# Router front inside the row projections, a shorter slot chain and resident value weights in a two-layer MoE decoder step

## What was changed

Seven edits in one:

1. A class `RouteFront` holds the router's front. `stage_project` and `stage_merge` call it tile by tile: ACT squares h, takes the root and copies two half tiles of transposes; DVE makes variance, reciprocal and the normed rows (one operation instead of two); PE transposes h itself and not the normed rows. norm_ffn is multiplied into the router's weights by GpSimd and 1/rms into the operation that adds the bias. PSUM: `po_py` has two buffers instead of three, `mg_tp` one instead of two.
2. The short tile stands at the eighth place of nine. Its high and low parts lie side by side in one 128-column operand, so 32 matmuls do instead of 48; ACT copies the lower half of the product (`lower`) and DVE adds twice.
3. `stage_route` keeps the chain alone. The prefix is a scan, one-hots are built by five large operations, the 18 matmuls run in three pieces, gates are made behind the slot table. The last tile's normed rows are made inside the chain and stored behind the three expert-weight loads. GpSimd's low parts go to DVE in `stage_experts`; the next two weight loads go to that stage's SP.
4. `stage_experts` gathers straight into `e_xg` after the transposes of the block before; `e_xn` and the copy go.
5. At the end of the first layer's experts w_v is loaded, split and kept (`wv_high`, `wv_low`).
6. `stage_values` makes both halves of a tile's values in one pass, the first tile in two half transposes.
7. Constants are loaded once, in `stage_load`, by two further DMAs.

The diff, cut to its core:

```diff
 class RouteFront:
...
+    def logits(self, pe, n):
+        last = n == TILES - 1
+        if n == 0:
+            pe.wait_ge(self.scaled, 1)
+        pe.wait_ge(self.xt_ok, 2 * n + (1 if last else 2))
+        after(pe, self.bias_ok, n)
...
+    def store(self, sp, n):
+        t = self.order[n]
+        sp.wait_ge(self.rows_ok, n + 1)
+        sp.dma_start(self.A["s_rows"][t * P:(t + 1) * P, :], self.rows[:, n % 2, :]).then_inc(self.stored[n % 2], 16)
...
 def stage_project
-    py = [c.ps(f"py{u}", [P, 2, 512]) for u in range(3)]
+    py = [c.ps(f"py{u}", [P, 2, 512]) for u in range(2)]
+    ORDER = list(range(TILES - 2)) + [TILES - 1, TILES - 2]
...
+            for n in range(TILES):
+                project(n, 0)
+                if n >= 2:
+                    F.logits(pe, n - 2)
+                if n >= 1:
+                    F.transposes(pe, n - 1, 0, added)
+                project(n, 1)
+                if n >= 1:
+                    F.transposes(pe, n - 1, 1, added)
+            F.logits(pe, TILES - 2)
+            for part in range(2):
+                F.transposes(pe, TILES - 1, part, added)
+            F.logits(pe, TILES - 1)
...
 def stage_route, sync
             for m in range(3):
                 sp.dma_start(R.raw[m][:, :, :], expert_weights(A, layer, m)[0]).then_inc(R.raw_ready[m], 16)
+            F.store(sp, T - 1)
+            for u in range(2):
+                sp.wait_ge(F.stored[u], 16 * ((T + 1 - u) // 2))
...
 def stage_experts, gpsimd
-            gather(1, xn)
             with pool.Fori(1, MBLK + 1) as b:
                 with pool.If(b <= last + 1):
-                    pool.wait_ge(gathered, b * 16 + 16)
+                    pool.tensor_copy(idx[:, :], R.slot_tok[:, bass.ds(b, 1)]).then_inc(index_ok, 1)
+                    pool.wait_ge(index_ok, b + ONE)
                     pool.wait_ge(xt_ps, b + ONE)
                     pool.sem_inc(passed, 1)
-                    pool.tensor_copy(xg[:, :], xn[:, :]).then_inc(xg_ok, 1)
-                    pool.wait_ge(xg_ok, b + 1 + ONE)
-                    gather(b + 1, xn)
+                    gather(b, idx[:, 0:1])
+                    pool.wait_ge(gathered, b * 16 + 16)
+                    pool.sem_inc(xg_ok, 1)
...
 def stage_experts, scalar
+                next_high(0)
+                rows(last)
+                next_high(1)
...
 def stage_values, tensor
             transposes(0)
             for t in range(TILES):
+                values(2 * t)
                 if t + 1 < TILES:
                     transposes(t + 1)
-                values(t)
-            for t in range(TILES):
-                values(TILES + t)
+                values(2 * t + 1)
...
 def stage_merge, vector
+            maxima(0)
+            weights(0)
             merge(0)
+            maxima(1)
+            weights(1)
+            low_part(0)
             merge(1)
-            low_part(0)
```

1058 lines of the change are left out of this document (604 added, 454 removed).

## The computation

```
h = x
layer 0: h = h + (B * conv3(C * hid)) @ w_out        # [C, B, hid] = split(rmsnorm(h) @ w_in)
         h = h + moe(rmsnorm(h, norm_ffn[0]))
layer 1: k, v = split(rmsnorm(h, norm_kv) @ w_kv); k = rope(k)
         q = rope(rmsnorm(h, norm_mix[1]) @ w_q); three groups of dilated window attention,
         o = outputs of the groups weighted by softmax of their denominators
         h = h + o @ w_o
         h = h + moe(rmsnorm(h, norm_ffn[1]))
y = rmsnorm(h, norm_final)

moe(t): group = argmax(softmax(t @ wg + bg))         # 4 groups
        le = (t @ we + be)[group]                    # 4 experts in the group, top 2
        gate = p(group) * p(expert) / sum of the two
        out += gate * ((silu(t @ w1[e]) * (t @ w3[e])) @ w2[e])    # 16 experts, 1024 -> 512 -> 1024
```

## Where the time went without the edit

| | |
|---|---|
| time, median of 3 runs | 2592.0 us (2591.37 to 2593.44) |
| the profiled execution's own time | 2587.16 us |
| its span | 2584.9 us |
| TensorE busy | 2270.1 us, 88% |
| VectorE busy | 1326.6 us, 51% |
| ScalarE busy | 956.7 us, 37% |
| GpSimd busy | 559.2 us, 22% |
| DMA | 427.45 MB, 165 GB/s in the mean |

### Its profile

How to read it: one execution, slowest core, us unless ns; L and a number is a source line. 1 busy time by engine, 2 the same in 40 slices (tenths; PEclk the granted TensorE clock), 3 DMA queues, 4 the chain that set the end, 5 groups by cost and what they waited for, 6 DMA issues and landing times. The chain is left out here.

```text
span 2584.9 us, 35767 instructions
## 1 busy us (share of the span) xinstructions
PE 2270.1 (88%) x12124; PEld 1984.7 (77%) x12125; DVE 1326.6 (51%) x1849; ACT 956.7 (37%) x1429; POOL 559.2 (22%) x309
## 2 busy tenths in 40 slices
PE   5999979659999996689999999994985899999980
PEld 4999967648888885478999999993765688888860
DVE  4445341555566851523555455544856455666545
ACT  4111121215456751320444444444112254565532
POOL 3423120222122220212222222112002221222213
PEclk8999989569999998799999999997995899999995
DMA  3111020527688965624234343446315355888556
GB/s 145 50 49 49 24 87 0 215 66 281 223 299 306 389 239 158 209 83 141 63 114 119 109 126 118 118 105 237 126 56 203 122 210 221 299 305 311 214 201 223
DMA packets 212777, 427.45 MB, mean 165 GB/s; under 512 B 34512, under 2 KB 87760, under 8 KB 209104
## 3 DMA queue, kind: packets, MB, share of 16 engines
q1 hardware_dynamic: 191920, 351.75, 39.2%
q0 software_dynamic: 12992, 47.19, 5.5%
q10 hardware_dynamic: 7776, 27.34, 2.6%
HBM read 351.25 MB, written 85.48 MB: 169 GB/s over the span
## 5 line engine op out<-in xcount | busy, mean ns | idle before, releaser
L1053 DVE TENSOR_TENSOR raw_low_w<-raw_w,raw_high_w 128x2048 fp32r<-128x2048 f32 x120 | 271.2, 2302 | 16.9 <-ACT raw_high_w L992 13.4
L1646 PE MATMUL hd_pj<-lb_xh,la_wh 128*128 128x384 f32 (+1 forms) x768 | 270.5, 352 | 6.0 <-PEq L1277 3.5
L1646 PE MATMUL hd_pj<-lb_xh,la_wl 128*128 128x384 f32 (+1 forms) x768 | 252.4, 329 | 0.0
L1646 PE MATMUL hd_pj<-lb_xl,la_wh 128*128 128x384 f32 (+1 forms) x768 | 251.8, 328 | 0.0
L1053 DVE TENSOR_TENSOR e_wl_w<-raw_w,e_wh_w 128x2048 fp32r<-128x2048 f32 x64 | 145.5, 2315 | 156.9 <-ACT e_wh_w L992 156.9
L992 ACT ACTIVATE raw_high_w<-raw_w 128x2048 fp32r<-128x2048 f32 x120 | 223.0, 1912 | 5.9 <-DMA raw_w<-in_expert_w 5.7
L915 POOL COPY e_xg<-e_xn 128x1024 f32<-128x1024 f32 x52 | 81.9, 1576 | 651.3 <-PE e_tp L936 643.8
L334 PE MATMUL cv_pp<-lx_xh,lx_wh 128*128 128x384 f32 (+1 forms) x576 | 188.4, 327 | 3.3 <-POOLq L51 3.3
L334 PE MATMUL cv_pp<-lx_xh,lx_wl 128*128 128x384 f32 (+1 forms) x576 | 188.2, 327 | 0.0
L334 PE MATMUL cv_pp<-lx_xl,lx_wh 128*128 128x384 f32 (+1 forms) x576 | 188.2, 327 | 0.0
L929 PE MATMUL e_py<-e_wh_w,e_hh 128*128 128x512 f32 x416 | 171.1, 411 | 14.4 <-DVE e_hl L1067 9.7
(11 more groups left out here) (253 smaller groups left out, 5074.6 us busy)
## 6 DMA issues: line engine op xcount, KB each, us to landing
raw_w<-in_expert_w SPq DMA_DIRECT2D x96, 2048.0 KB, 11.0
s_ys<-e_ys ACTq DMA_DIRECT2D x52, 512.0 KB, 6.0
s_ys<-e_zero SPq DMA_DIRECT2D x32, 512.0 KB
la_wr<-in_w_heads SPq DMA_DIRECT2D x32, 512.0 KB, 6.2
mg_og<-s_og SPq DMA_DIRECT2D x24, 520.0 KB, 4.9
h<-in_conv_w_in_t SPq DMA_DIRECT2D x7, 1536.0 KB, 6.1
s_rows<-r_rows SPq DMA_DIRECT2D x18, 512.0 KB, 2.6
s_og<-hd_ob SPq DMA_DIRECT2D x16, 520.0 KB, 6.1
```

The costliest lines, as they stand in the source:

```text
L1053: op = dve.tensor_tensor(wl[m][:, k, :], raw[m][:, k, :], wh[m][:, k, :].bitcast(F32), ALU.subtract)
L1646: mm = pe.matmul(pj[x % 2][:, 0:cn], w[:, q % 2, k, :], v[:, k, c0:c0 + cn], start=(k == 0 and m == 0), stop=(k == DK - 1 and m == 2))
```

## Timing with the edit

New time over old: 0.9557, so faster.

| | before | changed |
|---|---|---|
| time, median | 2591.68 us (2586.04 to 2593.44, 4 runs) | 2476.05 us (2473.55 to 2478.15, 4 runs) |
| ratio, 95% interval | | 0.9557 [0.9539, 0.9575] |
| span of the profiled execution | 2584.9 us | 2471.8 us |
| granted clock, mean | 0.924 | 0.946 |

The kernel became 115.6 us faster; 117 was forecast (2475, range 2458 to 2507). That total hides misses of both signs, so it is taken apart by landmarks: the start of one instruction at each seam, read in both timelines.

A forecast was written before the change was run, and what follows sets the result against it. The prediction held that gains come only at seams between stages, where TensorE stands still. Terms +1, -23.8, -16.8, -30.2 and -48.9 summed to -118.7; leaving 2 for clock falls, 2592.0 - 117 = 2475 us, range 2458 to 2507.

The forecast's parts named there:

- B: Rival in both projection loops: light logits and transposes between product halves lower TensorE's clock, costing 27 us, 2502; chance 0.14.
- C: Rival in the merge: DVE or ACT delays each tile through ACT's table loads, +14 us, 2489; chance 0.12.
- E: Rival in the experts: blocks wait if the direct gather exceeds 17.2 us, kernel slower, above 2592; chance 0.03.
- Front in the first projection: First router's front runs inside the projection, so the chain starts at 478 against 501.81: -23.8 us.
- two PSUM buffers remain: First projection: with two buffers instead of three, TensorE stands from 368.0 until the first add ends at 372.1.
- two more loads at the start: +1: Start of the kernel: two additional loads there cost 1 us.
- Chain to experts: From chain start to the experts' first transposes: -16.8 us in the first router (44.3 to 27.5), -17.5 in the second.
- gone are two stalls (8.6 less): First router's chain: stalls of 4.43 and 4.53 us, in the time of GpSimd's two low parts, vanish, saving 8.6 us.
- nine adds (5.72) become one scan, so 5.2 less: Router chain: nine adds taking 5.72 us become one scan taken at 0.5 us, saving 5.2 us.
- the chain is hidden by about 2 us and the transfer ends the stage: Router's end: weight loads and last store take 21.5 us against the chain's 19.4, so the transfer ends the stage.
- Values: Value stage with resident weights, TensorE-bound: last value matmul at 1152.3 against 1182.2, -30.2 us.
- loading and splitting the first half's weights stands ahead of the first product: Value stage before the change: weight loading and splitting precede the first product, behind 25.61 us idle at the first add.

The follow-up runs named there:

- 4: Changed kernel with the first projection's half-tile transposes and logits moved behind all nine products on TensorE; 2490.5 us in a single run.
- 8: Changed kernel with the experts' gather of 128 rows made twice in every block before TensorE may transpose; 2515.5 us in a single run.
- 2: Changed kernel with the two added constant transfers waited for in the first projection instead of the first stage; 2470.2 us in a single run.
- 5: Changed kernel with GpSimd again making the low parts of the first expert's w1 and w3 inside the router's stage; 2510.1 us in a single run.
- 3: Changed kernel with the third 2 MB expert-weight load issued at the expert stage's start, in both routers; 2482.8 us in a single run.
- 9: Changed kernel with VectorE's first large subtraction in the experts waiting on a bare semaphore behind GpSimd's first gather; 2478.9 us in a single run.
- 10: Changed kernel with prompt rows reloaded in three transfers, constants waited for later, and a bare semaphore behind the first gather; median 2466.73 us, ratio 0.9514 to before.
- 7: Changed kernel with value products in two passes over the tiles (all first halves, then all second), weights still resident; 2495.5 us in a single run.
- 12: Changed kernel with prompt rows in three transfers, constants waited for later, and VectorE's first subtraction waiting for a memset behind the gather; median 2464.97 us, ratio 0.9505.
- 6: Changed kernel with the 64-token tile's three products unpaired again (48 matmuls instead of 32) in both projections; 2482.4 us in a single run.

## Review

### Why the prediction was right, step by step

- **Total and rivals.** Right, 2476.05 for 2475. B (the clock) did not come: the granted clock over the middle of both loops was 1.00, and the light stretch between two halves of a product ran at full speed. The same work behind the products ran at 0.50 (4), so its place between products is what keeps the clock. The rule of the Trainium skill, "TensorE: Matmul & The Clock Gate", section "Part 4: PE-mode transpose", that transposes do not count as busy, agrees with 4 as far as that goes (logits stand among its transposes), and did not decide in the loop. C did not come: the tile period was 14.46 to 14.58 against 14.5, DVE waiting 0.9 us for ScalarE's copy at the place named. E did not come: TensorE waited for no gather but the first of each layer (and 8).
- **Front in the first projection**, -23.8 forecast, -22.3 measured: first product to last 126.7 us against 126.8 by the sum. The term that was mis-sized is the tail: 8.8 us from last add to chain instead of 7.1, since the last logits ran at the lower clock (3.6 us, not 1.7). The step "two PSUM buffers remain", from which the stall at the first add was argued, is wrong as a cause and right in size: with two buffers and no transposes in the loop TensorE did not stand (4). The same in the merge: 9.3 for 7.3, with 3.44 for the last logits, and 0.9 us more of ramp and products; that is the 3.1 us missing there.
- **Start**, +1 forecast, +4.3 measured: the step "two more loads at the start: +1" was wrong. The stage waits for the last landing (2), 3.5 us. The other 0.8 is within the spread: in kernels without a change ahead of it the first product came between 346.9 and 348.5.
- **Chain to experts**, -16.8 and -17.5 forecast, -16.2 and -18.6 measured: nearly right in size, wrong in its parts. The step "gone are two stalls (8.6 less)" missed a third, which hid in the row of nine adds: "nine adds (5.72) become one scan, so 5.2 less" counted its 3.8 us as the scan's gain. The sum held both, so the total came out, which was luck; stalls are 12.4 of the 19.4 us, the rewriting 7.0, and with GpSimd still at work it would have given 2.5 (5). The second stall does not lie in the time of the two low parts that the prediction names, which end at 506.42, but beside the next pair, from 512.94. The gates did not leave the way: they end the chain, 19.9 us behind its start, 1.5 behind the slot cast. And "the chain is hidden by about 2 us and the transfer ends the stage" was right in kind, but by 0.3 to 0.6 us (3). The first gather's issue of 2.93 us, where 1.07 to 1.20 is the price without VectorE beside it, is 1.7 to 1.9 us that the sum lacked. The Trainium skill, "SBUF — State Buffer", section "SBUF: two separate sides", says of the port pair that both engines use: the one that starts first holds it for its whole instruction, and the other is blocked; a VectorE operation with two inputs in SBUF counts among those that take it, against a GpSimd operation that reads SBUF. The trace agrees where a GpSimd subtraction started first (5) and where VectorE's did (9, 10). Where the gather's issue had started 0.05 to 0.08 us earlier, VectorE's subtraction took 2.27 to 2.29 us, no longer than otherwise (2.25 to 2.29), so there the measurement differs from the rule as the page puts it.
- **Values**, -30.2 forecast, -31.4 measured: right, but the account of it was wrong. The step that failed is "loading and splitting the first half's weights stands ahead of the first product": TensorE's 45.0 us of waits in the kernel before were for normed rows, 26.2 of them at the start. 21.4 of the 31.4 us come from the order, in which products start a tile earlier and 12 us of products a tile cover what VectorE and the gathers need; what is left for the weights and all else is 10.0 (7). The size came out because the sum was made of TensorE's own times and not of what the weights cost.
- **Merge's first product**: 5.3 us measured for 5.4.
- **Experts, gather, heads, combine**: 0 forecast, within 1 us by the landmarks. The heads stretch took 622.5 to 628.2 us in kernels in which nothing of it was changed. It goes with TensorE's wait there for GpSimd's part of the first weights: eight kernels with a wait of at most 2.7 us took 622.5 to 623.8, five with 3.8 to 5.4 took 625.9 to 628.2. What sets that wait stays open, and it is the reason why single runs say little below 5 us.
- **Slips in the working**, none of weight: the value stage's own terms give 29.9 and not 30.2, and its +2.8 for the split stands in no sum; 19.4 for the chain follows 20.0 without a row; 14.7 for the gather is 13.5 by the 3 and 10.5 beside it; "105 us from first to last product matmul" is 110.1 by its own sum.

### What to carry to other kernels

Work that is too light to keep TensorE's clock belongs between the halves of a product, not behind it: the same instructions cost 2.5 us a tile there and 5.0 alone. When a chain of small VectorE operations is slow, look first at what GpSimd does beside it; with its large subtractions at work the rewritten chain took 35.3 us, without them 18.4. When a stage loads weights and waits for rows, ask the trace which of the two TensorE waits for: here it was the rows, and the order of products gave twice what all else in that stage did. A row that stands for nine short operations can hide a stall, so compare its mean with that of such an operation elsewhere. And a stage that ends by a barrier pays for the landing of its last small transfer, so let the stage that needs the data wait for it.

### What the runs showed of the hardware

- A VectorE operation of 0.18 us took 4.45 us beside a GpSimd subtraction of 128 x 2048 elements that had started 0.1 us earlier; each of four such pieces held one VectorE operation to its end (5). Not every operation is held: two additions of 0.18 us that read PSUM ran unhindered beside such a piece (497.67 and 501.60 in the kernel before).
- The reverse holds for a gather's issue: it ended some 1.1 us behind the end of a VectorE subtraction (128 x 2048, 2.25 to 2.29 us) that had started first, 2.90 to 3.18 us in all, and took 1.07 to 1.20 where the gather had. The subtraction was not lengthened by a gather's issue that had started 0.05 to 0.08 us before it.
- A semaphore that GpSimd raises behind an indirect transfer in its program did not wait for the issue: VectorE began on it 0.19 us before the gather's row starts (9; rows of GpSimd are rough). One behind a memset did (12).
- Two transfers of constants (a 128 x 128 triangle and a table) behind two others moved the first matmul by 3.5 us by the wait for their landing (2).
- A matmul with 64 columns of operand and 512 of output costs what one with 128 costs, 0.21 to 0.24 us against 0.23 (6).
- Eight transposes and a tile's 20 logits take 2.5 us between the halves of a product, at a granted clock of 1.00, and 5.0 alone, at 0.50 (4).
